# A transformer block in which modulation columns, indexer products and three gate units advance together by quarters of the channels, with small loads put off and indexer scores ahead of the projections

**Profile.** One profiled execution on the slowest core, in us unless ns is written; L12 is line 12 of the kernel. 1 busy time (PEld: TensorE's weight loads), 2 busy tenths in 40 slices (PEclk: granted clock), 3 DMA queues, 4 the chain that ended last, 5 costly groups with the idle time before them and its releaser, 6 DMA issues.

```text
span 1014.6 us, 10976 instructions
## 1 busy us (share of the span) xinstructions
PE 855.8 (84%) x4311; PEld 439.7 (43%) x4311; DVE 292.1 (29%) x791; ACT 191.1 (19%) x485; POOL 72.4 (7%) x57
## 2 busy tenths in 40 slices
PE   3799999999999999999556888888877788787774
PEld 2354444444444334345433444444444444444442
DVE  1315999723433523223413101111111101110110
ACT  4205211243443540011210001111110001100110
POOL 1000000000000000000021011111111011110101
PEclk9899999999999999999768999999999989989998
DMA  9931000623500940295739999999999999999994
GB/s 333 383 147 49 36 0 1 248 84 136 179 17 1 318 179 1 76 418 214 285 112 404 378 409 407 393 418 416 411 404 400 419 401 409 406 402 385 402 411 149
DMA packets 52617, 269.84 MB, mean 266 GB/s; under 512 B 6610, under 2 KB 9954, under 8 KB 24932
## 3 DMA queue, kind: packets, MB, share of 16 engines
q1 hardware_dynamic: 43104, 255.50, 63.7%
q0 software_dynamic: 6912, 8.41, 3.6%
q10 hardware_dynamic: 2564, 5.43, 1.4%
HBM read 265.11 MB, written 12.58 MB: 274 GB/s over the span
## 4 chain that ended last, share of the span: by engine, by line
DMA 42%; PE 40%; DVE 11%; issue 2%; ACT 2%; SPq 1%; POOL 0%; POOLq 0%; ACTq 0%; DVEq 0%
DMA ring<-in_w_expert_gate 38%; PE bank L884 8%; PE bank L982 6%; PE bank L1003 5%; PE bank L1079 4%; DMA ring<-in_w_ada 3%; PE bank L927 3%; DVE idx L1254 3%; PE bank L774 3%; DVE top L1253 3%; PE bank L951 2%; PE bank L861 2%; PE bank L844 2%; PE bank L1090 2%; PE bank L801 1%
## 5 line engine op out<-in xcount | busy, mean ns | idle before, releaser
L1079 PE MATMUL bank<-ring,scr 128*64 128x256 f32 x1376 | 161.2, 391 | 39.4 <-ACT scr L745 24.3
L1079 PEld LDWEIGHTS bank<-ring,scr 128*64 128x64 f32 x1376 | 100.7, 141 | 101.6 <-issue 25.0
L884 PE MATMUL bank<-hT,ring 128*128 128x512 f32 x192 | 88.5, 594 | 2.1 <-ACT ring L632 2.1
L774 PE MATMUL bank<-con,scr 128*128 128x128 f32 x400 | 64.9, 296 | 29.4 <-DVE scr L1568 19.1
L861 PE MATMUL bank<-ring,hT 128*128 128x512 f32 x192 | 83.2, 593 | 0.7 <-ACT r L652 0.7
L774 PEld LDWEIGHTS bank<-con,scr 128*128 128x128 f32 x400 | 51.0, 179 | 73.5 <-issue 35.8
L1568 DVE TENSOR_TENSOR scr<-bank,scr 128x256 f32<-128x256 f32 x32 | 13.6, 425 | 240.4 <-PE bank L1079 240.4
L505 POOL DMA_INDIRECT out_y<-scr,row_i x32 | 49.7, 1554 | 420.0 <-DVE scr L1572 281.8
L1572 DVE SCALAR_TENSOR_TENSOR scr<-bank,weights_out,bias_ada 128x512 f32<-128x512 f32 x32 | 24.0, 751 | 175.9 <-PE bank L1090 175.9
L982 PE MATMUL bank<-r,ring 128*128 128x512 f32 x128 | 56.2, 595 | 0.8 <-DVE r L1346 0.8
L861 PEld LDWEIGHTS bank<-ring,hT 128*128 128x128 f32 x192 | 36.4, 190 | 46.7 <-issue 44.0
(11 more groups left out here) (209 smaller groups left out, 863.8 us busy)
## 6 DMA issues: line engine op xcount, KB each, us to landing
ring<-in_w_expert_gate SPq DMA_DIRECT2D x32, 2048.0 KB, 15.2
ring<-in_w_expert_up SPq DMA_DIRECT2D x11, 2048.0 KB, 10.4
ring<-in_w_expert_down SPq DMA_DIRECT2D x11, 2048.0 KB, 11.0
hT<-in_w_expert_up SPq DMA_DIRECT2D x11, 2048.0 KB, 10.5
qk<-in_w_expert_down SPq DMA_DIRECT2D x11, 2048.0 KB, 10.8
qk<-in_w_expert_up SPq DMA_DIRECT2D x10, 2048.0 KB, 10.2
r<-in_w_expert_down SPq DMA_DIRECT2D x10, 2048.0 KB, 10.6
ring<-in_w_ada SPq DMA_DIRECT2D x9, 2048.0 KB, 15.5
```

The costliest lines, as they stand in the source:

```text
L774: return nc.tensor.transpose(out, in_, ident)
L884: last = mm(GATE_BANKS[u][:, :], wide(cG[n, half])[:, k, P * d:P * (d + 1)], hT[:, k], start=k == 0, stop=k == KD - 1)
L1079: last = mm(bank[2 + n][64 * h:64 * (h + 1), 0:256], xT[:, k, SLOTS * s:SLOTS * (s + 1)], w[:, k, 256 * h:256 * (h + 1)], start=k == 0, st ...
```

**Starting point.**

| what | value |
|---|---|
| time, median of 3 runs | 1017.64 us (1017.48 to 1020.73) |
| profiled execution, its own time | 1016.56 us |
| its span | 1014.6 us |
| PE busy | 855.8 us, 84% |
| DVE busy | 292.1 us, 29% |
| ACT busy | 191.1 us, 19% |
| HBM | 274 GB/s over the span |
| granted TensorE clock, mean | 0.962 of full speed |

**Reference program.**

```python
# x (1, 512, 1024), D_MODEL 1024, all float32
def hybrid_layer(x, c, ...):
    mod = (c @ w_ada + b_ada)[:, None, :]
    sh_m, sc_m, gt_m, sh_f, sc_f, gt_f = jnp.split(mod, N_MOD, axis=-1)
    h = rms_norm(x, g_norm_mix) * (1.0 + sc_m) + sh_m
    proj = h @ w_in                      # 3908 columns
    qa, ka, va, qb, kb, vb, iq, ik, iw, gate_logits = jnp.split(proj, IN_SPLITS, axis=-1)
    # RMS norm per head and rope on qa, ka, qb, kb; rope on iq, ik
    y_a = swa_sink_attention(qa, ka, va, sinks_a)          # sliding window
    y_b = dsa_sparse_attention(qb, kb, vb, iq, ik, iw)     # indexer scores, top 128 keys of each query
    up = jnp.einsum('bsnw,nwd->bsnd', jnp.stack([y_a, y_b], axis=2), w_branch)
    gates = jax.nn.sigmoid(gate_logits.reshape(b, s, 2, dm))
    x = x + gt_m * (jnp.sum(gates * up, axis=2) @ w_out)
    h2 = rms_norm(x, g_norm_ffn) * (1.0 + sc_f) + sh_f
    return x + gt_f * hierarchical_moe(h2, ...)            # 32 experts, top 2 inside one group
```

**Change tried.**

- Each of the first four w_ada chunks holds all 1024 contraction rows of one quarter of the shift and scale columns (it was a quarter of the contraction rows, all columns). So one chunk yields the finished modulation of two of the eight blocks of channels.
- The indexer's and the first gate chunk's weights come in quarters too, each behind its w_ada quarter. TensorE takes the indexer products and those of gate units 0 to 2 quarter by quarter, then unit 3.
- A w_ada quarter takes 32 products of 128 columns; before, a chunk took 8 of 512.
- Only the identity and the rope frequencies are loaded first. The other constants, later biases, gains and router weights move behind the projection weights; x comes by token blocks; the bias goes to one partition of 32. Rope angles and their sine are computed ahead of the norm.
- The indexer's transposes and scores run before the projections of block 0, with no gate products between them. Before, these projections and 7 gate steps stood ahead of and among the transposes.
- `GATE_STEPS` sum to the same 7 units before the attention. The gate chunk that was loaded into R1 (cG of 1, 0) now goes to slot 3, so slots and order of the chunks behind it change.

```diff
         cA, cC, cB = 5, 6, 7
-        cG = {(0, 0): 8, (1, 0): 9, (0, 1): 10, (1, 1): 11}
-        cM = {(0, q): q for q in range(4)} | {(1, q): 12 + q for q in range(4)}
-        cM |= {(2, 0): 16, (2, 1): 19, (2, 2): 20, (2, 3): 22}
-        cBr = {0: 17, 1: 18}
-        cO = {1: 21, 0: 23}
-        chunk_slot = [0, 1, 2, 3, 4, 0, 1, 2, 3, R1, 3, 1, 2, 2, 2, 2, 2, 3, 1, HT, QK_LOW, QK_HIGH, HT, 2]
+        cG = {(1, 0): 8, (0, 1): 9, (1, 1): 10}
+        gate_first = slot(QK_LOW).rearrange("p (k n) -> p k n", k=KD)
+        cM = {(0, q): q for q in range(4)} | {(1, q): 11 + q for q in range(4)}
+        cM |= {(2, 0): 15, (2, 1): 18, (2, 2): 19, (2, 3): 21}
+        cBr = {0: 16, 1: 17}
+        cO = {1: 20, 0: 22}
+        chunk_slot = [0, 1, 2, 3, 4, 0, 1, 2, 3, 1, 3, 2, 2, 2, 2, 2, 3, 1, HT, QK_LOW, QK_HIGH, HT, 2]
...
-        chunks = ({c: ada(c, m, q) for (m, q), c in cM.items()}
-                  | {4: inproj(4, 1536, 324), cA: inproj(cA, 0),
+        chunks = ({c: ada(c, m, q) if m else ada_quarter(c, q) for (m, q), c in cM.items()}
+                  | {4: [], cA: inproj(cA, 0),
                      cC: [(kv_dst[:, :, 0], w_in[:, :, 512:768]), (kv_dst[:, :, 1], w_in[:, :, 1280:1536])],
                      cB: inproj(cB, 768)}
                   | {c: inproj(c, GATE0 + D * n + 512 * h) for (n, h), c in cG.items()}
...
-        through |= {cG[n, h]: (gate_pe, 8 * h + 4 * n + 4) for n in range(2) for h in range(2)}
+        through |= {c: (gate_pe, 8 * h + 4 * n + 4) for (n, h), c in cG.items()}
...
-        GATE_STEPS = {("project", 0): 3} | {("indexer", b): 1 for b in range(NB)}
-        GATE_STEPS |= {("project", 1): 8, ("heads", 0): 3, ("project", 2): 6, ("heads", 1): 3, ("project", 3): 16,
-                       ("heads", 2): 11, ("heads", 3): 2}
-        EARLY = 7
-        assert sum(GATE_STEPS.values()) == EARLY * KD
+        FIRST, EARLY = 4, 7
+        GATE_STEPS = {("project", 1): 2, ("heads", 0): 2, ("project", 2): 2, ("heads", 1): 2, ("project", 3): 2,
+                      ("heads", 2): 12, ("heads", 3): 2}
+        assert sum(GATE_STEPS.values()) == (EARLY - FIRST) * KD
         GATE_STEPS |= {("scores", g): n for g, n in enumerate((8, 6, 8, 7, 7, 6, 6))}
         GATE_STEPS |= {("first scores", g): n for g, n in enumerate((2, 4, 2, 2, 2, 2), 1)}
         GATE_STEPS |= {("tile", k): 1 for k in range(9)} | {("tile", 9): 1}
-        assert sum(GATE_STEPS.values()) == 2 * KD * KD
-        GATE_BANKS = [bank[u % 2] if u < EARLY else bank[7] for u in range(2 * KD)]
+        assert sum(GATE_STEPS.values()) == (2 * KD - FIRST) * KD
+        GATE_BANKS = [bank[6], bank[7], bank[0], bank[1]] + [bank[u % 2] if u < EARLY else bank[7]
+                                                             for u in range(FIRST, 2 * KD)]
+        XT_BANKS = bank[2:8] + [bank[0], bank[2]]
         UP_BANKS = ((bank[0], bank[1]), (bank[2], bank[4]), (bank[5], bank[6]))
         gate_steps_to = {}
-        _done = 0
+        _done = FIRST * KD
...
-            sp.dma_start(con[:, :], A["consts"]).then_inc(const_in, 16)
-            sp.dma_start(x_tok, A["x"][0].rearrange("(b p) d -> p b d", p=P)).then_inc(x_in, 16)
+            sp.dma_start(con[:, 0:CONST_FIRST], A["consts"][:, 0:CONST_FIRST]).then_inc(const_in, 16)
+            for b in range(NB):
+                sp.dma_start(x_tok[:, b], A["x"][0, P * b:P * (b + 1), :]).then_inc(x_in[b], 16)
+            def load_late():
...
             for i, pieces in enumerate(chunks):
                 before = [j for j in range(i) if chunk_slot[j] == chunk_slot[i]]
                 if before:
                     sp.wait_ge(*through[before[-1]])
-                elif chunk_slot[i] == R1:
-                    sp.wait_ge(is_dve, 3 * IDXH)
                 elif chunk_slot[i] == HT:
                     sp.wait_ge(gate_pe, 2 * KD)
                 elif chunk_slot[i] in (QK_LOW, QK_HIGH):
                     sp.wait_ge(s_pe, HEADS * len(GROUPS))
                 for dst, src in pieces:
                     sp.dma_start(dst, src).then_inc(chunk_in[chunk_slot[i]], 16)
+                if i < 4:
+                    k = slice(2 * i, 2 * i + 2)
+                    sp.dma_start(wide(4, 324)[:, k], w_in[:, k, 1536:GATE0]).then_inc(idx_in[i], 16)
+                    sp.dma_start(gate_first[:, k], w_in[:, k, GATE0:GATE0 + 512]).then_inc(gate_first_in[i], 16)
+                elif i == cB:
+                    load_late()
...
-            act.wait_ge(x_in, 16)
+            act.wait_ge(bias_zero, 1)
+            first_bias = A["b_ada"][:, 0:2 * D].rearrange("o (s q e n) -> s e o q n", s=2, q=4, e=2)
+            for g in range(4):
+                act.dma_start(bias_ada[32 * g:32 * g + 1, 0].rearrange("p (q n) -> p q n", q=4),
+                              first_bias[g // 2, g % 2]).then_inc(bias_in, 16)
+            act.wait_ge(ang_dve, 1)
+            nc.scalar.activation(rope_cs[:, :, :, :].rearrange("p b u d -> p (b u d)"), args,
+                                 ACT.Sin).then_inc(ang_act, 1)
             for b in range(NB):
+                act.wait_ge(x_in[b], 16)
                 nc.scalar.activation(sq_junk[:, b], x_tok[:, b], ACT.Square, accum_out=st[:, 0, b:b + 1]).then_inc(ss_act, 1)
...
-            evac_projection(0)
+                    store_gate(u)
+            for u in range(FIRST):
+                store_gate(u)
...
+            evac_projection(0)
             for b in range(1, NB):
                 root_heads(b - 1)
                 evac_projection(b)
...
+            pe.wait_ge(cols_dve, 1)
             for n in range(2 * NB):
                 b, h = n // 2, n % 2
                 if h == 0:
                     pe.wait_ge(x_scaled, b + 1)
-                if n >= 4:
-                    pe.wait_ge(xt_act, n - 3)
+                if n == 7:
+                    pe.wait_ge(xt_act, 1)
                 for k in range(4):
-                    last = transpose(bank[2 + n % 4][:, P * k:P * (k + 1)], x_tok[:, b, P * (4 * h + k):P * (4 * h + k + 1)])
+                    last = transpose(XT_BANKS[n][:, P * k:P * (k + 1)], x_tok[:, b, P * (4 * h + k):P * (4 * h + k + 1)])
                 last.then_inc(xt_pe, 1)
...
-            pe.wait_ge(cols_dve, 1)
-            for q in range(4):
-                modulate(0, q, bank[0])
-            modulation_columns(0, bank[0])
-            pe.wait_ge(xt_act, 2 * NB)
-            arrived(4)
-            for b in range(NB):
+            def modulate_quarter(q):
+                c = cM[0, q]
+                arrived(c)
+                w = slot(chunk_slot[c]).rearrange("p (k s n) -> p k s n", k=KD, s=2)
                 for k in range(KD):
-                    if b == 0:
-                        pe.wait_ge((h_dve, h_act)[k % 2], k // 2 + 1)
+                    for g in range(4):
+                        last = mm(bank[1][32 * g:32 * (g + 1), 0:P], cb[:, k],
+                                  w[:, k, g // 2, P * (g % 2):P * (g % 2 + 1)], start=k == 0, stop=k == KD - 1)
+                last.then_inc(ada_pe, 1)
+            def quarter_columns(q):
+                pe.wait_ge(first_rows_dve, q + 1)
+                of_rows = ident.rearrange("p (g r) -> p r g", g=4)[:, 0]
+                mm(bank[1][:, P:P + 4], mod[:, P * q:P * (q + 1)], of_rows, start=True, stop=True
+                   ).then_inc(first_cols_pe, 1)
+            def indexer_products(k):
+                pe.wait_ge((h_dve, h_act)[k % 2], k // 2 + 1)
+                for b in range(NB):
                     last = mm(bank[2 + b][:, 0:324], hT[:, k, P * b:P * (b + 1)], wide(4, 324)[:, k],
                               start=k == 0, stop=k == KD - 1)
-                last.then_inc(d_pe, 1)
+                    if k == KD - 1:
+                        last.then_inc(d_pe, 1)
+            def first_gates(u, ks):
+                for k in ks:
+                    last = mm(GATE_BANKS[u][:, :], gate_first[:, k, P * u:P * (u + 1)], hT[:, k],
+                              start=k == 0, stop=k == KD - 1)
+                if k == KD - 1:
+                    last.then_inc(gate_pe, 1)
+            modulate_quarter(0)
+            quarter_columns(0)
+            pe.wait_ge(xt_act, 2 * NB)
+            for q in range(4):
+                pe.wait_ge(idx_in[q], 16)
+                indexer_products(2 * q)
+                indexer_products(2 * q + 1)
+                pe.wait_ge(gate_first_in[q], 16)
+                first_gates(0, (2 * q, 2 * q + 1))
+                if q < 3:
+                    modulate_quarter(q + 1)
+                first_gates(1, (2 * q, 2 * q + 1))
+                if q < 3:
+                    quarter_columns(q + 1)
+                first_gates(2, (2 * q, 2 * q + 1))
+            first_gates(3, range(KD))
             def project(b):
@@ -886,16 +947,15 @@
                     if k == KD - 1:
                         last.then_inc(gate_pe, 1)
-            project(0)
-            gate_products(("project", 0))
             for b in range(NB):
```

(166 more changed lines are left out.)

12 lines of the change are left out of this document (removed).

**Predicted.** It took TensorE to bound the time up to the attention, then a load-order stall that reaches the end: 1017.6 - 3.5 (start) + 12.5 (stall) - 1 (absorbed) + about 2 (small products) = 1027.6; predicted 1027 us, 8 in 10 between 1016 and 1035.

**Outcome.** Slower: a run takes 2.4% more time than it did.

| what | before | after |
|---|---|---|
| median | 1017.56 us (4 runs, 1017.31 to 1020.73) | 1043.06 us (4 runs, 1042.04 to 1046.96) |
| profiled execution / its span | 1016.56 / 1014.6 us | 1046.96 / 1045.1 us |
| mean granted clock | 0.962 | 0.953 |

The change makes the kernel slower: ratio 1.0236, 95% interval 1.0212 to 1.0261. TensorE's busy time rose only from 855.8 to 863.1 us in a span that is 30.5 us longer, so most of this is waiting. Those had a median of 1020.30 us (13 runs, 1016.74 to 1026.75) for the first four experiments and of 1019.02 us (11 runs) for the last two, so a ratio is not exactly the quotient of two medians given here, and a difference of 1 to 2 us between two medians is not clear of noise.

What follows compares the result with a forecast made beforehand.

Steps and rivals of the forecast that it cites:

- Slower, through a w_ada chunk stuck behind a gate chunk in slot 3: First attention group: w_ada chunk 11 queues behind chunk 10, which waits for gate unit 7; TensorE idles 12 to 13 us.
- absorbed later: After the first attention group's wait: perhaps 1 us of the delay is taken up later.
- The predicted sum: Whole kernel: 1017.6 - 3.5 + 12.5 - 1, plus about 2 us for small products, is 1027.6 us.
- The start's own gain of 3 to 4 us: Before the attention: TensorE would reach the attention 3 to 4 us earlier; the sum takes 3.5 us.
- The pieces: Start: first quarter's indexer products near 26 us, quarters end near 71, unit 3 near 78, scores near 90.
- small products: Start: 128-column w_ada products, more and smaller, could lose up to 2 us a quarter; the sum takes about 2 us.
- TensorE was the last engine before the attention: Before the attention: TensorE was last by some us, and VectorE's chain from block 0's norm (112.98 us) moves by nothing.
- The rival: Start gains 12 us or more, later slack takes half of the stall: 1012 us; chance of faster 0.13.

Runs made afterwards that it cites:

- the first four experiments: Changed kernel with w_ada chunk ahead of gate chunk (1.0121), slot 1's branch chunk ahead of slot 3's (1.0149), both (1.0035); kernel before with two queue waits (1.0242).
- the last two: Changed kernel with both load-order edits, plus block 0's projections back ahead of the indexer's scores (1.0207), or gate unit 3 behind those projections (0.9967).
- All five variants of the changed kernel: Changed kernel with w_ada chunk first (1.0121), branch chunks swapped (1.0149), both (1.0035); both plus block 0's projections ahead (1.0207) or gate unit 3 later (0.9967).

**Why the prediction had the right direction and a range that was too low.**

**The main cause.** The change moved one gate chunk from a buffer of its own into slot 3, and with it the places of the chunks behind it. The load queue takes its list strictly in order and waits where a slot isn't free, so twice a chunk that TensorE needs soon stood behind one that can't be loaded yet: TensorE waited 12.73 us in the first attention group and 9.10 us near the end of the attention. With only the order of four chunks put right, the ratio to the kernel before fell from 1.0236 to 1.0035; with only these two queue waits put into the kernel before, its ratio was 1.0242. So nearly all of the loss is the order of the loads, and the rearranged start is not needed for it.

**Slower, through a w_ada chunk stuck behind a gate chunk in slot 3: right.** 12 to 13 us were predicted and 12.73 measured.

**What hangs on such a wait: missed.** I took 1 us off, absorbed later, and counted nothing for the clock. In the trace the granted clock fell to 0.50 and the 8 products behind the wait took 3.64 us instead of 1.92, and those after them were slow too: of the 15.7 us that the lag grew there, 12.73 are the wait and 3.0 the clock. The lag against the kernel before was 17.7 us right after the second group's w_ada products began (245.04 against 227.3 us) and still 17.8 us at 357.4 us: nothing was absorbed. The gaps of TensorE that are left there, 0.69 to 1.39 us for ScalarE or VectorE, are as long in both kernels. The Trainium skill's page "TensorE: Matmul & The Clock Gate", section "What's actually happening", names 1.2 GHz as the clock of an idle array and 2.4 GHz as that of a busy one; the 0.50 and the 1.00 in the rows agree.

**The second wait: the step that failed.** I followed slot 3 for one chunk and stopped. The next chunk in slot 3 is a branch chunk. It now waits for gate unit 15 instead of 11, so both branch chunks (4 MB) are issued together at 346.5 us, ahead of a w_ada chunk that TensorE wanted at 366.1 us and got at 375.2. The lag rose from 17.8 us to 26.9 us there, and to 28.3 us at the next stage. The predicted sum holds nothing for this wait. With the branch chunks' order put right alone, the ratio fell from 1.0236 to 1.0149, about 9 us.

**The start's own gain of 3 to 4 us: failed.** The pieces were right: indexer products from 26.5 us (26 predicted), the last gate unit done at 78.5 (78), and small products that cost nothing (a w_ada quarter in 32 products of 128 columns took 1.95 us, a chunk in 8 products of 512 columns takes 1.92), for which the sum had 2 us. But the indexer's scores ended at 92.5 instead of 90 us, their products partly at the lower clock after a gap (granted clock 0.61 at first, 9.70 against 8.01 us), and VectorE's norm of block 0 moved from 112.98 to 116.43 us. The step that failed is that TensorE was the last engine before the attention. It had to wait 2.92 us for VectorE at the third head transposes, and the attention started 2.1 us later than before, not 3.5 us earlier. In the four kernels with this start, which differ in the order of the loads alone, these transposes come 73.9 us after block 0's norm (190.37 and 116.43 us here), so VectorE sets them. It was last in the kernel before as well. There the chain that ended last runs through VectorE from the indexer's top 128 keys on and comes back to TensorE only at 189.45 us, behind the norm of another block:

```profile
112.98 1.50 DVE hst L1263
...
186.96 1.50 DVE hst L1263
...
188.70 0.22 ACT hst L611
188.91 0.49 ACT ring L632
...
189.45 2.84 PE bank L884 x6
```

How late the attention then starts depends on the clock. From the third head transposes to the attention TensorE took 18.5 us here, and 15.6, 17.2 and 17.1 us in the three other kernels with this start, whose wait was 2.91 us each time; where it took 15.6 us the granted clock stayed at 1.00, and the attention began at 205.67 us, 1.1 us ahead of the kernel before. Moving one gate unit of 6.9 us behind block 0's projections, with the load order put right, started the norm 6.5 us and the attention 4.2 us earlier and took the time to 1015.77 us, ratio 0.9967 (0.9948 to 0.9987). In that kernel the chain that ended last runs through TensorE from block 0's projections at 85.8 us up to the attention, with short stretches of ScalarE and none of VectorE. So the start's lead was there, and it was spent on gate products that stood ahead of VectorE's long chain, and on the lower clock behind the wait that this brought.

**The sum.** Predicted: 1017.6 us, less 3.5 for the start, plus 12.5 for the first wait, less 1 absorbed later, plus 2 for small products, 1027.6 us. By the trace: +2.1 at the start of the attention, +14.5 by the scores behind the first group's w_ada products (the wait and the slow products), +1.2 by the second group's w_ada products (slow products again), +9.2 for the second wait, and +1.3 up to the branch products, 28.3 us in all. The medians differ by 25.5 us, the two profiled executions by 30.4: that of the changed kernel was the slowest of its four, and that of the kernel before (1016.56 us) was below each of its four runs. So the rows can overstate the difference by some us.

**The rival**, that the start gains 12 us and later slack takes up half of the wait: neither part happened.

**What to carry to other kernels.**

Where one queue loads everything in order, a new home for one buffer changes the condition of every later chunk in that home, and each of these conditions also delays all that stands behind it; list for each chunk the event that it waits for and the event that needs it, down to the end of the list, before looking at the stage that was changed. An early start of TensorE was worth here what it did for VectorE, whose chain ended last before the attention: look in the trace for the engine that the chain runs through, put the work that feeds it first, and fillers behind it.

**What was not expected of the hardware.**

The same gap can cost or not cost clock. At the third head transposes TensorE waited for VectorE in the changed kernel and in that with the one w_ada chunk put ahead of the gate chunk, whose start is the same. In the changed kernel:

```profile
190.37 2.40 PE L801 MATMUL bank<-con,scr 128*128 128x128 f32 x10 [2.92 <-DVE scr L1357]
192.56 12.33 PE L945 MATMUL bank<-hT,ring 128*128 128x512 f32 x24
```

And in the other:

```profile
190.08 1.31 PE L801 MATMUL bank<-con,scr 128*128 128x128 f32 x10 [2.91 <-DVE scr L1357]
191.22 10.47 PE L945 MATMUL bank<-hT,ring 128*128 128x512 f32 x24
```

The granted clock from 190 to 193 us was 0.50 in the first and 1.00 in the second, and the same products took 3 us more.

Before the output projection TensorE waits 2.11 us for VectorE in both the kernel before and the changed one. In the changed kernel, windows:

```profile
453.00:455.00 2.00, 0.01 (x1) 0.00 (x0) 1.92 (x4) 0.00 (x0) 0.00 (x0) 1.00 0.39 82
455.00:457.00 2.00, 1.88 (x3) 0.89 (x4) 0.22 (x3) 0.00 (x0) 0.00 (x0) 0.68 0.98 362
457.00:459.00 2.00, 2.00 (x4) 0.67 (x3) 0.00 (x0) 0.00 (x0) 0.00 (x0) 0.50 1.01 414
```

The clock fell to 0.50 after the gap, and the 8 products of the stage took 8.83 us; in the kernel before the clock stayed at 1.00 after the same gap and they took 7.13. All five variants of the changed kernel show 8.83, and the kernel before with the two waits added shows 7.13, so the waits alone don't bring it. The Trainium skill's page "TensorE: Matmul & The Clock Gate", section "What's actually happening", says that the point of the transition isn't tied to the kernel's own start and varies. That fits the first pair. In the second the split follows the kernel in all eight profiled executions, one of each kernel, which chance alone would rarely give, and no run here shows what brings it. These 1.7 us are a candidate for part of what stays of the loss when both chunk orders are put right. No run here isolates it.
